# Reordering the last products of a hybrid mixer: state-space products first, retention between the halves of z

## The diff under test

TensorE's program for the end of each mixer gets another order. Before, it was: first half of z, retention scores, state-space products, attention transposes, retention values, second half of z, state-space offset, attention values, retention rows, two filler products. Now the state-space products (their two token blocks apart) come first, then retention values and attention transposes, the first half of z, attention values, the retention rows, the second half of z and the offset. The range z accumulates in bank seven instead of banks of the pair, its two halves of input channels change places, and attention rows are transposed into bank four. VectorE adds the within-chunk part to the skip part in a step of its own (`ssd_skip`) ahead of z, and the offset is scaled in one operation for both groups. The orders on ScalarE and VectorE follow, an extra square root is placed in ScalarE's program behind the gate of z, and the filler products go.

```diff
                 return 0, P, KC * NE
             return 0, P, UW
 
+        def rows_half(r, half):
+            return 1 - half if r == R_Z else half
+
         def k_rows(w, half, c0, width):
             return w[half * KH * P:(half + 1) * KH * P, c0:c0 + width].rearrange("(k p) f -> p k f", p=P)
 
         def unit_source(u):
             kind, layer, t, half = UNITS[u]
             if kind == "in":
-                return k_rows(a["w_in"][layer], half, RANGES[t][0], RANGES[t][1])
+                return k_rows(a["w_in"][layer], rows_half(t, half), RANGES[t][0], RANGES[t][1])
             if kind == "out":
                 return a["w_out"][layer][2 * P * t:2 * P * (t + 1), :].rearrange("(c p) n -> p c n", p=P)
             if kind in ("gate", "up"):
@@ -381,7 +384,7 @@
 
         IN_ROWS = [(b, b) for b in range(4)]
         ALL_ROWS = [(b, 4 + b) for b in range(4)]
-        RET_ROWS, DA_ROWS, SSM_ROWS = [(3, 4)], [(0, 5)], [(1, 6), (2, 7)]
+        RET_ROWS, DA_ROWS, SSM_ROWS = [(3, 4)], [(0, 4)], [(1, 6), (2, 7)]
 
         def row(layer, name):
             first, width = ROWS[name]
@@ -581,7 +584,7 @@
                     last.then_inc(s["hi_t"], 1)
 
             def evict(layer, r):
-                pair = 2 * (r % 2)
+                pair = 7 if r == R_Z else 2 * (r % 2)
                 act.wait_ge(s["rstd_ready"], 2 * layer + 1)
                 act.wait_ge(used, after("in", layer, r))
                 dst = {R_VZ: vz[:, :, 0:512], R_RQK: rqk[:], R_RVG: rvg[:], R_Z: vz[:, :, 512:768]}[r]
@@ -768,24 +771,25 @@
                 split_hi(1)
                 ssd_weights(c)
                 evict(c, R_RVG)
+                attend_rows(c, 0)
                 split_hi(1)
-                attend_rows(c, 0)
+                ssd_state(c)
                 ret_gate(c)
                 ssd_gate(c, 0)
+                ret_out(c)
+                attend_maps(c, 1)
+                ret_root(c)
                 split_hi(1)
-                ssd_state(c)
-                attend_maps(c, 1)
-                ret_out(c)
-                ret_root(c)
-                evict(c, R_Z)
-                ssd_gate(c, 1)
                 attend_rows(c, 1)
                 transposed_hi(12 * c + 4, RET_ROWS, None)
+                evict(c, R_Z)
                 attend_root(c)
-                split_hi(1)
+                ssd_gate(c, 1)
+                nc.scalar.activation(x_root, x_ms, ACT.Sqrt)
                 transposed_hi(12 * c + 5, DA_ROWS, None)
                 ssd_norm(c)
                 ssd_root(c)
+                split_hi(1)
                 transposed_hi(12 * c + 6, SSM_ROWS, None)
                 split_hi(2)
                 if c == 0:
@@ -1068,19 +1072,18 @@
                     blk = big[:, q * 512:(q + 1) * 512].rearrange("p (h l) -> p h l", h=HG)
                     tt(blk, blk, cbm[:, g, tb:tb + 1, :].to_broadcast([P, HG, P]), ALU.mult).then_inc(s["m_ready"], 1)
 
-            def ssd_out(c):
-                dve.wait_ge(s["ydiag"], c + 1)
+            def ssd_skip(c):
+                dve.wait_ge(s["ydiag"], 2 * (c + 1))
+                tt(xdt[:, 0, :], ps[:, 6, :], xs[:, 0, :], ALU.add)
+                tt(xs[:, 1, :], ps[:, 7, :], xs[:, 1, :], ALU.add).then_inc(s["y_read"], 1)
+                dve.wait_ge(s["y_read"], c + 1)
+
+            def ssd_gated(c):
                 dve.wait_ge(s["yoff"], c + 1)
-                for g in range(SSM_G):
-                    last = tt(xdt[:, 1, 256 * g:256 * g + 256].rearrange("p (h d) -> p h d", h=HG),
-                              ps[:, 5 - g, 0:256].rearrange("p (h d) -> p h d", h=HG),
-                              per_head(exp_cum1[:, HG * g:HG * g + HG], HG, SSM_P), ALU.mult)
-                last.then_inc(s["ssd_read"], 1)
-
-            def ssd_gated(c):
-                tt(xs[:, 1, :], ps[:, 7, :], xs[:, 1, :], ALU.add)
-                tt(xdt[:, 0, :], ps[:, 6, :], xs[:, 0, :], ALU.add).then_inc(s["y_read"], 1)
-                dve.wait_ge(s["y_read"], c + 1)
+                link(tt(xdt[:, 1, :].rearrange("p (g h d) -> p g h d", g=SSM_G, h=HG),
+                        ps[:, 5:7, 0:256].rearrange("p g (h d) -> p g h d", h=HG),
+                        exp_cum1.rearrange("p (g h o) -> p g h o", g=SSM_G, o=1)
+                        .to_broadcast([P, SSM_G, HG, SSM_P]), ALU.mult))
                 link(tt(xdt[:, 1, :], xdt[:, 1, :], xs[:, 1, :], ALU.add))
                 dve.wait_ge(s["z_silu"], 2 * (c + 1))
                 tt(xdt[:], xdt[:], vz[:, :, 256:768], ALU.mult).then_inc(s["y_ready"], 1)
@@ -1139,6 +1142,7 @@
                 o3, g = head_scale(raw_flat[:, 0:512], r_ms, row(c, "ret"), "r_root", c)
                 link(tt(o3, o3, g, ALU.mult))
                 dve.wait_ge(s["g_silu"], c + 1)
+                dve.wait_ge(s["at_t"], 2 * c + 2)
                 tt(xn[:, :, RET_OFF:RET_OFF + 256], raw_flat[:, 0:512].rearrange("p (b d) -> p b d", b=TB),
                    rvg[:, :, 256:512], ALU.mult).then_inc(s["rows_ready"], 1)
 
@@ -1260,15 +1264,15 @@
                 ssd_inputs(c)
                 split_lo(1)
                 ssd_weights(c)
+                attend_maps(c, 1)
+                ret_decay(c, (2, 3))
                 split_lo(1)
-                ret_decay(c, (2, 3))
-                attend_maps(c, 1)
-                split_lo(1)
+                ssd_skip(c)
                 ret_squares(c)
                 ret_out(c)
-                ssd_out(c)
+                split_lo(1)
+                attend_squares(c)
                 transposed_lo(12 * c + 4, RET_ROWS, None)
-                attend_squares(c)
                 attend_out(c)
                 ssd_gated(c)
                 transposed_lo(12 * c + 5, DA_ROWS, None)
@@ -1555,6 +1559,8 @@
                         pe.wait_ge(s["evicted"], BY_TOKEN(c, r - 2))
                     if r == R_RQK:
                         pe.wait_ge(s["dt_read"], c + 1)
+                    if r == R_Z:
+                        pe.wait_ge(s["y_read"], c + 1)
                     if r == R_RVG:
                         pe.wait_ge(s["rt_read"], c + 1)
                 w = unit(width)
@@ -1574,7 +1580,7 @@
                         else:
                             out, opens = ps[:, pair + tb, 0:width], True
                         for k in range(KH):
-                            last = mm3(out, h_cols(half * KH + k, tb), [v[:, k, tcols:width] for v in w],
+                            last = mm3(out, h_cols(rows_half(r, half) * KH + k, tb), [v[:, k, tcols:width] for v in w],
                                        half == 0 and k == 0 and opens, half == 1 and k == KH - 1)
                 last.then_inc(used, 1)
 
@@ -1634,24 +1640,27 @@
                                   a_dt[:, tb, h:h + 1].to_broadcast([P, P]), tri_le)
                     last.then_inc(s["rowcum"], 1)
 
-            def ssd_second(c):
-                pe.wait_ge(s["m_ready"], 4 * c + 4)
+            def ssd_state(c):
                 pe.wait_ge(s["dec_ready"], c + 1)
+                pe.wait_ge(s["m_ready"], 4 * c + 3)
                 for g in range(SSM_G):
                     last = mm(ps[64 * g:64 * g + 64, 4, 0:256], b_tok[:, 64 * g:64 * g + 64],
                               xdec[:, 256 * g:256 * g + 256])
                 last.then_inc(s["st_done"], 1)
-                for tb in range(TB):
-                    for h in range(SSM_H):
-                        i = 8 * tb + h
-                        last = mm(ps[:, 6 + tb, 64 * h:64 * h + 64], big[:, i * P:(i + 1) * P],
-                                  xdt[:, tb, 64 * h:64 * h + 64])
+
+            def ssd_within(c, tb):
+                pe.wait_ge(s["m_ready"], 4 * c + 2 * (tb + 1))
+                for h in range(SSM_H):
+                    i = 8 * tb + h
+                    last = mm(ps[:, 6 + tb, 64 * h:64 * h + 64], big[:, i * P:(i + 1) * P],
+                              xdt[:, tb, 64 * h:64 * h + 64])
                 last.then_inc(s["ydiag"], 1)
 
             def ssd_offset(c):
-                pe.wait_ge(s["st_read"], c + 1)
+                pe.wait_ge(s["y_read"], c + 1)
                 for g in range(SSM_G):
-                    last = mm(ps[:, 5 - g, 0:256], xbc[64 * g:64 * g + 64, 5, P:S], state[64 * g:64 * g + 64, :])
+                    last = mm(ps[:, 5 + g, 0:256], xbc[64 * g:64 * g + 64, 5, P:S],
+                              state[64 * g:64 * g + 64, :])
                 last.then_inc(s["yoff"], 1)
 
             def toeplitz():
@@ -1832,19 +1841,19 @@
                 ssd_rowcum(c)
                 project(c, R_RVG, 1)
                 attend_values(c, 0)
+                ssd_state(c)
+                ssd_within(c, 0)
+                ret_scores(c, (2, 3))
+                ssd_within(c, 1)
+                ret_values(c)
+                attend_turn(c, 1)
                 project(c, R_Z, 0)
-                ret_scores(c, (2, 3))
-                ssd_second(c)
-                attend_turn(c, 1)
-                ret_values(c)
+                attend_values(c, 1)
```

(11 more changed lines are left out.)

## What the kernel has to compute

```python
h = rmsnorm(x, attn_norm[layer])
proj = h @ w_in[layer]
(da_q, da_k, da_v, ssm_z, ssm_xbc, ssm_dt, ret_q, ret_k, ret_v, ret_g) = jnp.split(proj, split_pts, axis=-1)
out_a = diff_attention(...)     # softmax maps, p0 - lam * p1, times values, rmsnorm by head
out_b = ssd_mixer(ssm_z, ssm_xbc, ssm_dt, ...)
out_c = retention(...)          # scores * decay, times values, rmsnorm by head, silu(g) * o
x = x + jnp.concatenate([out_a, out_b, out_c], axis=-1) @ w_out[layer]
x = x + (swiglu(...) if layer % 2 == 0 else moe_swiglu(...))
...
# in ssd_mixer, over chunks
cb = jnp.einsum('bclhn,bcshn->bhcls', cm, bm) * lmat
y_diag = jnp.einsum('bhcls,bcshp->bclhp', cb, xdt)
y_off = jnp.einsum('bclhn,bchpn,bhcl->bclhp', cm, prev, jnp.exp(a_cs))
y = (y_diag + y_off + xs * d_skip[:, None]).reshape(b, s, SSM_WIDTH)
y = rmsnorm(y * jax.nn.silu(z), norm_g)
```

## Baseline

| what | value |
|---|---|
| median of 3 runs | 1438.23 us (1437.62 to 1438.45) |
| the profiled execution: time, span | 1439.17 us, 1437.3 us |
| granted TensorE clock over the span | 0.996 |
| busy share of TensorE, VectorE, ScalarE | 98%, 81%, 69% |
| chain that ended last | PE 90%, DVE 5%, ACT 3%, issue 1% |
| end of the mixer in layer 0, in layer 1 (state-space rows transposed) | 123.3 us, 440.2 us |
| HBM read over the span | 429.30 MB, mean of read and write 305 GB/s |

### One profiled run, no edit

The page is one execution under the profiler, slowest core; times in us unless marked ns, Lnnn a source line. Parts: engine busy times, 40 slices in busy tenths (PEclk is TensorE's granted clock), DMA queues, the critical chain, the costliest instruction groups (busy, mean ns, idle before and its releaser), DMA issues.

```text
span 1437.3 us, 19925 instructions
## 1 busy us (share of the span) xinstructions
PE 1411.2 (98%) x7406; PEld 1196.5 (83%) x7406; DVE 1164.5 (81%) x1018; ACT 993.0 (69%) x950; POOL 47.3 (3%) x47
## 2 busy tenths in 40 slices
PE   9998999999998999999999999999999999999997
PEld 8887999988886788888888888888888888888885
DVE  6967554547967788988988898888889889989887
ACT  7666434336775677877777777787787777778775
POOL 2000000000000000000000000000000000000000
PEclk9999999999999999999999999999999999999999
DMA  9553555355435799999999999999999999999993
GB/s 355 205 176 118 175 177 186 123 182 193 140 97 180 276 371 386 350 387 388 381 373 388 387 362 388 387 360 387 388 367 381 388 387 361 388 387 361 387 388 147
DMA packets 216519, 438.46 MB, mean 305 GB/s; under 512 B 8384, under 2 KB 14672, under 8 KB 216464
## 3 DMA queue, kind: packets, MB, share of 16 engines
q1 hardware_dynamic: 212272, 423.42, 81.8%
q0 software_dynamic: 3904, 14.21, 3.3%
q10 hardware_dynamic: 288, 0.08, 0.0%
HBM read 429.30 MB, written 8.39 MB: 305 GB/s over the span
## 4 chain that ended last, share of the span: by engine, by line
PE 90%; DVE 5%; ACT 3%; issue 1%; DMA 0%; ACTq 0%; DVEq 0%
PE ps L1506 87%; PE ps L1918 2%; DVE w_lo L920 1%; ACT w_hi L532 1%; DVE xn L945 0%; PE ps L1901 0%; DVE xdt L942 0%; PE ps L1526 0%; DVE xbc L945 0%; DVE raw L942 0%; DVE w_lo L942 0%; DMA gains<-p_gains_dram 0%; ACT xn L560 0%; ACT hT_hi L579 0%; ACT w_hi L551 0%
## 5 line engine op out<-in xcount | busy, mean ns | idle before, releaser
L942 DVE TENSOR_TENSOR w_lo<-stage,w_hi 128x2048 fp32r<-128x2048 f32 (+1 forms) x340 | 766.3, 2270 | 104.8 <-ACT w_hi L551 99.9
L551 ACT ACTIVATE w_hi<-stage 128x2048 fp32r<-128x2048 f32 x336 | 644.7, 1919 | 176.2 <-PE ps L1506 170.5
L1506 PE MATMUL ps<-w_hi,hT_hi 128*128 128x512 f32 (+1 forms) x1088 | 428.4, 394 | 3.1 <-DVE hT_lo L942 2.3
L1506 PE MATMUL ps<-w_hi,hT_lo 128*128 128x512 f32 (+1 forms) x1088 | 421.2, 387 | 0.0
L1506 PE MATMUL ps<-w_lo,hT_hi 128*128 128x512 f32 (+1 forms) x1088 | 420.4, 386 | 0.0
L1506 PEld LDWEIGHTS ps<-w_hi,hT_hi 128*128 128x128 f32 x1088 | 204.8, 188 | 45.0 <-issue 5.2
L1506 PEld LDWEIGHTS ps<-w_hi,hT_lo 128*128 128x128 f32 x1088 | 204.6, 188 | 42.5
L1506 PEld LDWEIGHTS ps<-w_lo,hT_hi 128*128 128x128 f32 x1088 | 205.0, 188 | 38.7
L920 DVE TENSOR_TENSOR w_lo<-stage,w_hi 128x2048 fp32r<-128x2048 f32 (+4 forms) x72 | 146.6, 2041 | 97.0 <-ACT w_hi L532 96.8
L1506 PE MATMUL ps<-w_hi,hid_hi 128*128 128x512 f32 x536 | 210.3, 392 | 0.0
L1506 PE MATMUL ps<-w_hi,hid_lo 128*128 128x512 f32 x536 | 208.7, 389 | 0.0
(11 more groups left out here) (247 smaller groups left out, 825.5 us busy)
## 6 DMA issues: line engine op xcount, KB each, us to landing
stage<-e_gate_dram SPq DMA_DIRECT2D x112, 1024.0 KB, 8.2
stage<-e_up_dram SPq DMA_DIRECT2D x112, 1024.0 KB, 8.5
stage<-e_down_dram SPq DMA_DIRECT2D x112, 1024.0 KB, 8.1
stage<-w_in_dram SPq DMA_DIRECT2D x20, 1024.0 KB, 7.1
stage<-w_gate_dram SPq DMA_DIRECT2D x10, 1024.0 KB, 5.1
stage<-w_up_dram SPq DMA_DIRECT2D x10, 1024.0 KB, 5.1
stage<-w_down_dram SPq DMA_DIRECT2D x10, 1024.0 KB, 4.8
stage<-w_out_dram SPq DMA_DIRECT2D x8, 1024.0 KB, 5.0
```

What stands on the lines that cost most here:

```text
L551: return nc.scalar.activation(out, in_, ACT.Copy)
L942: return nc.vector.tensor_tensor(out, a_, b_, op)
L1506: return nc.tensor.matmul(out, lhsT, rhs, start=start, stop=stop, skip_group_check=True)
```

## Forecast, written ahead of the run

The prediction took TensorE as the bound: 3.59 us a layer of waits and filler, less 1.3 staying, gives 2.3 a layer, 4.6 in both; less 0.5 for queue effects, 1438.2 - 4.1 = 1434.1 us, range 1431.8 to 1437.6.

## Measured

The edit saved 0.52% of the run time.

The kernel after the change takes 1430.1 us, median of 5 runs (1429.56 to 1430.91), against 1437.62 us (1437.07 to 1438.45) for the kernel before in runs beside it: ratio 0.9948, 95% interval 0.9937 to 0.9960, that is 7.5 us less (5.8 to 9.1).

A forecast was written before the change was run, and what follows sets the result against it.

The forecast's parts named there:

- TensorE bounds the kernel and mixer time reaches the end: Whole kernel: waits give TensorE 90% of the span, so time saved at the mixer's end should reach the end nearly whole.
- the filler's 1.25 us is a term of the sum: TensorE, mixer's end: four filler products take 1.25 us, counted within the 3.59 us a layer; the change deletes them.
- 3.59 us a layer stood to be won: TensorE, mixer's end: five stalls (0.28, 0.63, 0.53, 0.46, 0.44 us) plus 1.25 us filler, 7.2 us in both layers.
- 1.3 us of waits would stay: TensorE, each layer: 0.8 to 0.9 us for low parts of the retention columns, 0.4 us ahead of the retention rows.
- the gated product starts about 2 us earlier: VectorE, mixer's end: gated product at 115.7 instead of 117.9 us, which moves the state-space rows ahead.
- 0.5 us would be lost to queue effects not followed: Deduction of 0.5 us from the 4.6 us gain in both layers, for queue effects the prediction hadn't followed.
- z's second half behind the retention transposes covers their eviction: TensorE, mixer's end: 24 products of z, about 3 us, placed behind the retention transposes cover their eviction.
- the early add frees VectorE: Mixer's end: the add that frees banks six and seven is taken early, so z waits for nothing; no size given.
- the clock might fall behind nine us of narrow products: TensorE before z: two falls a layer cost 6.8 us, kernel about 1441 us; slower was given 0.08.

## Review

### Why the change gained more than was predicted

**The main cause.** The end of the mixer is set by a chain over VectorE and ScalarE that starts when TensorE has finished the retention values and ends with the state-space rows: retention squares, root, rows, attention squares, attention rows, gate of z, norm. It takes 19 us in either kernel: before from 104.23 us (the next product on TensorE) to 123.18 us, after from 98.81 to 117.97 us. The change ends the retention values 8.8 us after the start of the attention values of the first query block instead of 12.5 us, because z's first half (3.05 us on TensorE) and the attention transposes (0.93 us) no longer stand ahead of them, and lets TensorE do z's two halves while the chain runs. From those attention values to the transposes of the state-space rows (the stretch), the traces show 31.55 and 28.20 us in layer 0, 31.54 and 28.17 us in layer 1: 6.7 us in both, of 7.5 us measured (interval 5.8 to 9.1). The forecast did not name this move; it booked the gain as waits that would be covered and filler that would go.

With the retention values alone put back behind the attention transposes and z's first half (and z in bank zero again) the retention rows were transposed 3.3 us later in each layer and the kernel took 1440.4 us, above the 1437.6 us of the kernel before. The stretch grew by 5.8 and 5.0 us there; 2.5 and 1.7 us of that are products slowed by a fall of the granted clock.

The kernel before, first TensorE, then VectorE, with the two ends of the first part of the chain and the gated product (`xdt,vz`):

```profile
101.63 2.79 PE L1506 MATMUL ps<-rvg,score_t 128*128 128x64 f32 x24
104.23 0.36 PE L1506 MATMUL ps<-w_hi,hT_hi 128*128 128x256 f32 x1
```
```profile
105.09 0.69 DVE L942 TENSOR_TENSOR raw<-raw 128x512 f32<-128x512 f32 x1 [2.24 <-ACT raw L551]
...
112.29 0.68 DVE L942 TENSOR_TENSOR qk_t<-qk_t 128x512 f32<-128x512 f32 x1
...
117.86 1.23 DVE L942 TENSOR_TENSOR xdt<-xdt,vz 128x1024 f32<-128x1024 f32 x1
...
121.51 1.67 DVE L945 SCALAR_TENSOR_TENSOR xn<-xdt,small,rows 128x256 f32<-128x256 f32 x4
```

The same rows of VectorE in the kernel after:

```profile
99.71 0.69 DVE L946 TENSOR_TENSOR raw<-raw 128x512 f32<-128x512 f32 x1 [0.90 <-ACT raw L554]
...
107.03 0.68 DVE L946 TENSOR_TENSOR qk_t<-qk_t 128x512 f32<-128x512 f32 x1
...
112.64 1.22 DVE L946 TENSOR_TENSOR xdt<-xdt,vz 128x1024 f32<-128x1024 f32 x1
...
116.30 1.67 DVE L949 SCALAR_TENSOR_TENSOR xn<-xdt,small,rows 128x256 f32<-128x256 f32 x4
```

The attention squares start at 112.29 us and the state-space rows end at 123.18: 10.9 us, and in the kernel after (107.03 to 117.97) again 10.9 us. But the squares start 0.2 us before the output projection in the kernel before (112.52) and 2.4 us before it after the change (109.44). TensorE needs 8.8 us from the output projection to the state-space rows' transposes, and after the change only 8.5 us of the chain are left then, so TensorE no longer waits for it. The start of the output projection, which waits for the low parts of the retention columns from the first part of the same chain, then counts as much as the chain's end: with these low parts put ahead of the attention squares the wait of 0.32 us went, one of 0.17 us came before the state-space rows, and the stretch shrank by only 0.05 us.

That the chain is as long as before is the sum of changes that offset each other. Two adds of the state-space skip part (1.3 us) left it, while the low parts of the retention columns and the scaling of the offset came in, with 0.65 and 0.7 us. From the retention squares to the retention rows it takes 0.9 us longer (the root waits for ScalarE, 1.20 us idle on VectorE instead of 0.28), and from there to the attention squares 0.8 us less.

**That TensorE bounds the kernel and mixer time reaches the end: right.** All but 0.3 us of the difference at the second mixer's end is still there at the last expert, by the traces.

**That the filler's 1.25 us is a term of the sum: right in the sum, wrong as a cause.** Taken away by itself from the kernel before it moved nothing (ratio 1.0002, 0.9993 to 1.0012); the wait behind it grew from 0.63 to 1.71 us. It counts only because the wait around it was shortened.

**Where the forecast fell short.** By the traces a layer gained 3.35 us where 2.05 us were forecast (3.59 of listed waits and filler, less 1.3 that would stay, less half of the 0.5 us taken off in all). Three terms make up the difference of 1.3 us: 0.58 us that no idle row lists, 0.48 us of waits that did not stay, and 0.25 us of the deduction. They are taken in turn below.

**That 3.59 us a layer stood to be won: this is the term that was too small.** The prediction added TensorE's rows of idle time. From the output projection on, the three waits listed 1.43 us, and the stretch there shrank by 2.05 us, from 10.81 to 8.76. The three waits are those before the attention rows, before their low parts and before the state-space rows. The idle column starts at a product's end, while the next product of a steady stream starts before that end. Kernel before, TensorE:

```profile
118.75 0.39 PE L1506 MATMUL ps<-w_lo,hT_hi 128*128 128x512 f32 x1
118.98 0.39 PE L1506 MATMUL ps<-w_hi,hT_lo 128*128 128x512 f32 x1
```

The spacing is 0.23 us and the duration 0.39. The product behind these started at 119.89 us with 0.53 us of idle time listed; it could have started at 119.21, so 0.68 us was lost. The same reckoning gives 0.62 us for a wait listed as 0.46 and 0.60 for one listed as 0.44: 1.90 us for 1.43. The 0.15 us left is not resolved; the first products behind a wait follow each other at 0.31 us instead of 0.23. Ahead of the output projection listed and measured gain agree (1.34 and 1.30 us). The Trainium skill, "TensorE: Matmul & The Clock Gate", section "Step-by-step: what each phase is for", says that the drain of one product overlaps the filling of the next; by that rule the overlap is lost at each wait. The trace agrees that products in a stream overlap, with 0.16 us between duration and spacing, and that waits cost about as much more than is listed (0.15, 0.16 and 0.16 us).

**That 1.3 us of waits would stay: too much.** 0.50 us stayed before the retention rows (0.4 forecast) and 0.32 us before the output projection (0.8 to 0.9 forecast). So 3.59 - 0.82 = 2.77 us of listed idle time and filler, plus the 0.58 us not listed, make the 3.35 us. The times of the forecast were better than its sum. The stretch starts 1.78 us sooner in the trace of after (90.00 for 91.78); on the clock of the trace before, the low parts of the retention columns were forecast at 111.3 us and were done at 111.1, TensorE was forecast to be ready for the output projection at 110.5 us and was at 110.9, and the projection started at 111.2, 1.30 us sooner than before. A start at 111.3 alone promised 1.2 us up to there, where the sum of waits left 0.9.

**That the gated product starts about 2 us earlier: too little.** Within the stretch it started 3.4 us earlier (22.64 us behind the attention values instead of 26.08), at 114.4 us on the clock of the trace before where 115.7 was forecast. With 115.7 and the 5.3 us from there to the state-space rows, these rows would have been ready at 121.0 us, and TensorE, 8.8 us behind a start at 111.3, at 120.1: a wait of 0.9 us that the sum left out. It isn't there, because the rows came sooner; that this omission cost the forecast nothing is luck.

**That 0.5 us would be lost to queue effects not followed: none showed inside the mixers.** The 0.3 us given back behind the second mixer is the nearest to it, and what gives it back is open.

**That z's second half behind the retention transposes covers their eviction: right, but a smaller part.** With it put back ahead of them the kernel took 1432.4 us and the mixer's end came later by 0.8 us a layer, not by the 1.9 us of filler and wait that it seemed to cover.

**That the early add frees VectorE: right.** With the two adds, 1.3 us, put back behind the retention rows, the kernel took 1434.7 us and the mixer's end came 1.35 us later where the clock held. Such costs of single steps can't be summed to the gain, since each is measured with the others in place.

**That the clock might fall behind nine us of narrow products: it did not.** In the kernel after the granted clock is 1.00 from 72 to 446 us. The fall seen at 74 us in the trace of before (0.83 over 10 us) was no property of that kernel: a second trace of it shows 1.00 there.

**What stays open.** 7.5 us were timed; by the traces 6.7 us are won in the mixers and 6.4 us reach the last expert, which is within the interval. Clock falls may be part of the rest. The run of the kernel after with a mean granted clock of 0.999 took 1429.56 us and the six such runs of the kernel before 1435.45 to 1436.05 us, 5.9 to 6.5 us apart, but whether the kernel before suffers more falls on average isn't shown.

### What to carry to other kernels

Size a reordering by the chain that ends the stage, from the product that starts it to the rows that close it, and not by the idle rows of the engine that waits: starting the chain 3.6 us sooner gave 3.35 us, while the listed waits and filler that went came to 2.77. This holds only while the waiting engine's own work is the shorter; here it had come within 0.2 us of the chain. Where idle rows are all there is, add the gap between a product's duration and its spacing for every wait that goes. Here filler in front of a wait cost nothing and its removal alone gained nothing; it starts to count when the wait around it is filled with real work.

### What the runs showed of the hardware

Waits of 1.4 to 1.7 us on TensorE were sometimes, not always, followed by a granted clock of one half, 1.2 instead of 2.4 GHz. In the kernel before without its filler it fell behind both waits of 1.71 and 1.72 us. With the retention values put back it fell in both layers (waits of 1.66 and 1.67 us), with the two adds put back behind one of two waits of 1.65 us, and with z's second half put back behind neither of two waits of 1.63 us. Behind the wait of 1.36 to 1.38 us at 73 us it fell in 2 of 8 traces. One such fall lasted from 74.2 to 78 us and cost 1.6 us: the same products took 18.46 us with it and 16.86 us without. A fall where other engines were the bound cost nothing: without the filler the mixer's end took as long with the clock at 0.69 over 5 us as before at 1.00.
